# Letting the first eight attention units start on their own rows, with the latent rows rotated on GpSimd

### What is the reference?

```python
def mixer_gqa_mla(a, w_in, gqa_qn, gqa_kn, mla_qn, w_uq, mla_kvn, w_ukv, w_out, row_cs, col_cs, mla_cs):
    ...
    q_a, k_a, v_a, c_q, c_kv, k_r = jnp.split(a @ w_in, AB_SPLITS, axis=-1)
    q_a = axial_rotary(rms_norm(q_a.reshape(b, s, 2, 4, 64), gqa_qn), row_cs, col_cs)
    k_a = axial_rotary(rms_norm(k_a.reshape(b, s, 2, 64), gqa_kn), row_cs, col_cs)
    o_a = dense_blocked_attention(q_a, k_a, v_a, 64 ** -0.5)       # 8 heads, "GQA"
    q_m = (rms_norm(c_q, mla_qn) @ w_uq).reshape(b, s, 8, 64 + 32)
    q_m = concatenate([q_m[..., :64], apply_rotary(q_m[..., 64:], *mla_cs)])
    kv = (rms_norm(c_kv, mla_kvn) @ w_ukv).reshape(b, s, 8, 64 + 64)
    k_m = concatenate([kv[..., :64], broadcast(apply_rotary(k_r, *mla_cs))])
    o_m = dense_blocked_attention(q_m, k_m, kv[..., 64:], 96 ** -0.5)   # 8 latent heads, "MLA"
    return jnp.concatenate([o_a, o_m], axis=-1) @ w_out
```

### Which lines change?

The GQA rows no longer wait for the latent ones. Their inverse root is no longer multiplied into the q rows but into the scale and the bias of the exponentials. The squares move to ScalarE, the first tile's rotation ahead of the latent split, and the copy of kT to ScalarE. The rotation of the latent rows moves from VectorE to GpSimd, behind that engine's transfers. The latent heads are transposed through one bank (7) beside the units: at step i = 2 to 9 of the attention loop one set of four transposes (q heads at even steps, copied by ScalarE; k heads at odd ones, copied by VectorE). Chunk 10 is split before the copies of the input product, chunks 11 and 12 at steps 11 and 14 of the attention loop.

```diff
-Z_BANKS = ((0, 384), (384, 768), (768, ZW))
+Z_BANKS = ((0, 512), (512, 768), (768, ZW))
...
+        SPLIT_AT = (11, 14)
...
             post_gain(1)
             pool.dma_start(wr[:, :, :], kt_rows(moe_w_router[0])).then_inc(wr_in, 16)
+
+            steps = [0]
+
+            def link(ins):
+                steps[0] += 1
+                ins.then_inc(rope_step, 1)
+                pool.wait_ge(rope_step, steps[0])
+
+            def rotate(out, rows_, cos, sin, half, a, b):
+
+                pool.tensor_tensor(a, rows_, cos, ALU.mult)
+                lo, hi = slice(0, half), slice(half, 2 * half)
+                pool.tensor_tensor(b[..., lo], rows_[..., hi], sin[..., lo], ALU.mult)
+                link(pool.tensor_tensor(b[..., hi], rows_[..., lo], sin[..., hi], ALU.mult))
+                return pool.tensor_tensor(out, a, b, ALU.add)
+
+            mlC = table("mlC").rearrange("p (t n) -> p t n", t=T)
+            mlS = table("mlS").rearrange("p (t n) -> p t n", t=T)
+            spare = zqk.rearrange("p t n -> p (t n)")
+            hb = [P, T, MH, MR]
+            ma, mb = (spare[:, i * 512:(i + 1) * 512].rearrange("p (t h n) -> p t h n", t=T, h=MH) for i in range(2))
+            ka, kb, kro = (spare[:, 1024 + i * 64:1024 + (i + 1) * 64].rearrange("p (t n) -> p t n", t=T) for i in range(3))
+            pool.wait_ge(tab_in, 16)
+            pool.wait_ge(qk_ok, 1)
+            pool.wait_ge(sq_ok, 1)
+            link(rotate(kro, zl[:, :, ZKR - ZCQ:], mlC, mlS, MR // 2, ka, kb))
+            pool.wait_ge(qk_tr, 3)
+            pool.tensor_copy(km[:, :, :, MN:], kro.unsqueeze(2).to_broadcast(hb)).then_inc(mrow_ok, 1)
+            pool.wait_ge(up_ok, T)
+            rotate(qm[:, :, :, MN:], qm[:, :, :, MN:], mlC.unsqueeze(2).to_broadcast(hb),
+                   mlS.unsqueeze(2).to_broadcast(hb), MR // 2, ma, mb).then_inc(mrow_ok, 1)
...
-                    s = GQA_SCALE if u < N_GQA else MLA_SCALE
                     for t in range(T):
+                        s = hq[:, 0, u, t:t + 1] if u < N_GQA else MLA_SCALE
...
             pre(0)
-            ahead(C_UQ + 1)
+            ahead(C_UQ + 2)
 
             for t in range(T):
                 first_or_used(act, z_mm, 1, C_UQ - 1, t)
                 zb = ps[:, 3 * t:3 * t + 3, :]
                 copy(zl[:, t, :], zb[:, 2, 0:ZW - ZCQ]).then_inc(zl_ok, 1)
-                copy(zqk[:, t, 0:384], zb[:, 0, 0:384])
-                copy(zqk[:, t, 384:ZV], zb[:, 1, 0:ZV - 384])
-                copy(zv[:, t, :], zb[:, 1, ZV - 384:384]).then_inc(z_ok, 1)
+                copy(zqk[:, t, 0:ZK], zb[:, 0, 0:ZK])
+                copy(zqk[:, t, ZK:ZV], zb[:, 1, 0:ZV - ZK]).then_inc(z_ok, 1)
+                copy(zv[:, t, :], zb[:, 1, ZV - ZK:256])
             for t in range(T):
                 act.wait_ge(lat_gained, t + 1)
                 upper(latTh[:, :, t * P:(t + 1) * P], lat[:, :, t * P:(t + 1) * P], lat_hi)
 
             act.wait_ge(z_ok, T)
+            act.activation(sq, zqk, ACT.Square).then_inc(sq_ok, 1)
...
-            ahead(C_UQ + 2)
             for t in range(T):
                 first_or_used(act, up_mm, 1, C_UQ, t)
                 copy(qm[:, t, :, :].rearrange("p h n -> p (h n)").rearrange("p (b n) -> p b n", b=2),
                      ps[:, 2 * t:2 * t + 2, 0:384], hrs[:, t, 10:11]).then_inc(up_ok, 1)
-            ahead(C_UKV + 2)
             act.wait_ge(qk_tr, 3)
+            copy(kT.rearrange("p j n -> p (j n)"), bank(2)).then_inc(kT_ok, 1)
             for t in range(T):
                 first_or_used(act, up_mm, 2, C_UKV, t)
                 kv = pair(4 + 2 * t).rearrange("p (h n) -> p h n", h=MH)
                 copy(km[:, t, :, 0:MN], kv[:, :, 0:MN], hrs[:, t, 11:12])
                 copy(vm[:, t, :, :], kv[:, :, MN:], hrs[:, t, 11:12]).then_inc(up_ok, 1)
-            ahead(C_UKV + 3)
-            for b in range(4):
-                act.wait_ge(mla_tr, b + 1)
-                copy(qmT[0:MQ, 2 * b:2 * b + 2, :].rearrange("p h n -> p (h n)"), ps[0:MQ, b, :]).then_inc(mqT_ok, 1)
-            attention(0, N_U0, 2)
+
+            def heads_T(i):
+                if i in SPLIT_AT:
+                    ahead(C_UQ + 3 + SPLIT_AT.index(i))
+                b, kind = divmod(i - 2, 2)
+                if 0 <= b < 4 and kind == 0:
+                    act.wait_ge(mla_tr, 2 * b + 1)
+                    copy(qmT[0:MQ, 2 * b:2 * b + 2, :].rearrange("p h n -> p (h n)"), ps[0:MQ, 7, :]).then_inc(mqT_ok, 1)
+
+            attention(0, N_U0, 2, heads_T)
...
+                    if u < N_GQA:
+                        q = dve.tensor_tensor(snm[:, b, :], smax[:, b, :], hq[:, 1, u, :], ALU.mult)
+                    else:
+                        q = dve.tensor_scalar(snm[:, b, :], smax[:, b, :], -MLA_SCALE, None, ALU.mult)
+                    q.then_inc(sc_max, 1)
...
-            ahead(C_UQ + 1)
-
+            ahead(C_UQ + 2)
+
+            sa, sb_ = probs0[:, 0:2, :], probs0[:, 2, :]
+
+            def turned(t, first, heads, i):
+
+                n = heads * HD
+                src = zqk[:, t, first:first + n]
+                v5 = "p (h a f n) -> p h a f n"
+                cos = rot[:, 2 * i, t:t + 1, :].to_broadcast([P, heads, HD])
+                sinv = rot[:, 2 * i + 1, t, :].rearrange("p (a f n) -> p a f n", a=2, f=2)
+                s5 = src.rearrange(v5, h=heads, a=2, f=2)
+                b5 = sb_[:, 0:n].rearrange(v5, h=heads, a=2, f=2)
+                a_ = sa[:, t, 0:n]
+                dve.tensor_tensor(a_.rearrange("p (h n) -> p h n", h=heads),
+                                  src.rearrange("p (h n) -> p h n", h=heads), cos, ALU.mult)
+                for f in range(2):
+                    q = dve.tensor_tensor(b5[:, :, :, f, :], s5[:, :, :, 1 - f, :],
+                                          sinv[:, :, f, :].unsqueeze(1).to_broadcast([P, heads, 2, 16]), ALU.mult)
+                link(q)
+                return a_, sb_[:, 0:n]
+
+            def q_rows(t):
+                a_, b_ = turned(t, ZQ, NQ, 0)
+                return dve.tensor_tensor(qr[:, t, :], a_, b_, ALU.add)
+
+            def k_rows(t):
+                a_, b_ = turned(t, ZK, NKV, 1)
+                return dve.tensor_tensor(a_, a_, b_, ALU.add)
+
+            dve.wait_ge(z_ok, 1)
+            link(q_rows(0))
             for t in range(T):
                 dve.wait_ge(lat_tr, t + 1)
                 dve.tensor_tensor(lat[:, :, t * P:(t + 1) * P], bank(6 + t, 3 * P).rearrange("p (k n) -> p k n", k=3),
                                   of(gT[:, 48:51], P), ALU.mult).then_inc(lat_gained, 1)
+            link(k_rows(0))
             for t in range(T):
                 dve.wait_ge(lat_hi, t + 1)
                 at = (slice(None), slice(None), slice(t * P, (t + 1) * P))
                 lower(latTl[at], lat[at], latTh[at], lat_split)
 
-            dve.wait_ge(z_ok, T)
-            sq = xf[:, 0:T * ZV].rearrange("p (t n) -> p t n", t=T)
-            link(dve.tensor_tensor(sq, zqk, zqk, ALU.mult))
+            dve.wait_ge(sq_ok, 1)
             for t in range(T):
                 q = dve.tensor_reduce(hss[:, t, 0:10], sq[:, t, :].rearrange("p (h n) -> p h n", h=10), AX_X, ALU.add)
             link(q)
             dve.tensor_scalar(hss[:, :, 0:10], hss[:, :, 0:10], 1.0 / HD, None, ALU.mult).then_inc(hss_ok, 1)
-            ahead(C_UQ + 2)
-
-            sa, sb_ = probs0[:, 0, :], probs0[:, 1, :]
+            dve.wait_ge(z_ok, 2)
+            link(k_rows(1))
+            dve.wait_ge(hrs_ok, 1)
             for t in range(T):
-                for first, heads, i in ((ZQ, NQ, 0), (ZK, NKV, 1)):
-                    n = heads * HD
...
+                a3 = sa[:, t, 0:NKV * HD].rearrange("p (h n) -> p h n", h=NKV)
+                for u in range(2):
+                    q = dve.tensor_tensor(kr[:, t, :, u, :], a3, of(hrs[:, t, NQ:NQ + NKV], HD), ALU.mult)
+            link(q)
+            dve.sem_inc(k_rows_ok, 1)
+            q_rows(1).then_inc(qk_ok, 1)
+            for k, factor in ((0, GQA_SCALE), (1, -GQA_SCALE)):
+                q = dve.tensor_scalar(hq[:, k, :, :], hrs[:, :, 0:NQ].rearrange("p t h -> p h t"), factor, None, ALU.mult)
+                q.then_inc(hq_ok, 1)
             for t in range(T):
-                dve.wait_ge(qk_tr, t + 1)
+                dve.wait_ge(qk_tr, (1, 3)[t])
                 dve.tensor_copy(qT[:, :, t * P:(t + 1) * P], bank(t).rearrange("p (c n) -> p c n", c=4)).then_inc(qkT_ok, 1)
-            dve.wait_ge(qk_tr, 3)
-            dve.tensor_copy(kT.rearrange("p j n -> p (j n)"), bank(2)).then_inc(qkT_ok, 1)
...
+            dve.wait_ge(hq_ok, 2)
+
+            def heads_T(i):
+                if i in SPLIT_AT:
+                    ahead(C_UQ + 3 + SPLIT_AT.index(i))
+                b, kind = divmod(i - 2, 2)
+                if 0 <= b < 4 and kind == 1:
+                    dve.wait_ge(mla_tr, 2 * b + 2)
+                    dve.tensor_copy(kmT[0:MQ, 2 * b:2 * b + 2, :].rearrange("p h n -> p (h n)"), ps[0:MQ, 7, :]).then_inc(mkT_ok, 1)
+
```

(75 more changed lines are left out.)

### Where does the old version spend its time?

The page is one execution under the profiler, slowest core; times in us unless marked ns, Lnnn a source line. Parts: engine busy times, 40 slices in busy tenths (PEclk is TensorE's granted clock), DMA queues, the critical chain, the costliest instruction groups (busy, mean ns, idle before and its releaser), DMA issues.

```text
span 1818.8 us, 21467 instructions
## 1 busy us (share of the span) xinstructions
PE 1710.1 (94%) x8903; PEld 1441.4 (79%) x8903; DVE 1237.4 (68%) x1008; ACT 1040.5 (57%) x934; POOL 31.3 (2%) x39
## 2 busy tenths in 40 slices
PE   7698999997999799999999799999999999999996
PEld 6467999986887678778778799998887887887865
DVE  4755545456655488888888454544888888888884
ACT  4454444355444377677767343434777777776763
POOL 1000000000000010000000000000000000002000
PEclk9698999998999899999999899999999999999998
DMA  8703555553651199999999655556999999999960
GB/s 276 285 30 129 186 184 185 187 185 115 208 187 57 45 340 374 349 380 372 347 388 365 220 185 186 185 186 209 347 363 359 372 367 366 375 341 388 390 240 23
DMA packets 190494, 467.33 MB, mean 257 GB/s; under 512 B 7566, under 2 KB 7616, under 8 KB 190368
## 3 DMA queue, kind: packets, MB, share of 16 engines
q1 hardware_dynamic: 183472, 440.62, 68.3%
q0 software_dynamic: 5680, 20.75, 3.1%
q10 hardware_dynamic: 1216, 4.21, 0.6%
HBM read 449.82 MB, written 15.73 MB: 256 GB/s over the span
## 4 chain that ended last, share of the span: by engine, by line
PE 87%; DVE 6%; ACT 3%; issue 2%; DMA 2%; SPq 0%; ACTq 0%; DVEq 0%
PE ps L1299 27%; PE ps L1301 27%; PE ps L1300 27%; PE ps L1285 4%; DVE wlo L384 2%; PE ps L1582 1%; ACT whi L377 1%; PE ps L1357 1%; DVE xn L884 1%; DMA raw<-in_moe_w_gate 1%; DVE h L886 1%; DMA raw<-in_moe_w_down 1%; DVE arena L871 0%; DVE xTl L852 0%; DMA h<-in_x 0%
## 5 line engine op out<-in xcount | busy, mean ns | idle before, releaser
L384 DVE TENSOR_TENSOR wlo<-raw,whi 128x2048 fp32r<-128x2048 f32 (+1 forms) x422 | 955.6, 2270 | 427.8 <-ACT whi L377 426.8
L377 ACT ACTIVATE whi<-raw 128x2048 fp32r<-128x2048 f32 (+1 forms) x422 | 799.1, 1898 | 432.9 <-PE ps L1301 410.2
L1299 PE MATMUL ps<-wlo,fr_arena 128*128 128x512 f32 (+1 forms) x1428 | 572.7, 401 | 14.3 <-DVE fr_arena L852 6.1
L1301 PE MATMUL ps<-whi,fr_arena 128*128 128x512 f32 (+1 forms) x1428 | 566.2, 396 | 0.7 <-issue 0.7
L1300 PE MATMUL ps<-whi,fr_arena 128*128 128x512 f32 (+1 forms) x1428 | 566.2, 397 | 0.0
L1299 PEld LDWEIGHTS ps<-wlo,fr_arena 128*128 128x128 f32 x1428 | 270.0, 189 | 80.8 <-DVE wlo L384 9.6
L1301 PEld LDWEIGHTS ps<-whi,fr_arena 128*128 128x128 f32 x1428 | 270.1, 189 | 64.7
L1300 PEld LDWEIGHTS ps<-whi,fr_arena 128*128 128x128 f32 x1428 | 270.3, 189 | 60.6
L1299 PE MATMUL ps<-xTl,whi 128*128 128x256 f32 x896 | 255.6, 285 | 13.1 <-issue 10.7
L1300 PE MATMUL ps<-xTh,whi 128*128 128x256 f32 x896 | 255.3, 285 | 0.0
L1301 PE MATMUL ps<-xTh,wlo 128*128 128x256 f32 x896 | 255.3, 285 | 0.0
(11 more groups left out here) (179 smaller groups left out, 874.1 us busy)
## 6 DMA issues: line engine op xcount, KB each, us to landing
raw<-in_moe_w_gate SPq DMA_DIRECT2D x112, 1024.0 KB, 6.0
raw<-in_moe_w_up SPq DMA_DIRECT2D x112, 1024.0 KB, 6.3
raw<-in_moe_w_down SPq DMA_DIRECT2D x112, 1024.0 KB, 5.9
raw<-in_dil_w_qkv SPq DMA_DIRECT2D x18, 1024.0 KB, 5.2
raw<-in_ffn_w_gate SPq DMA_DIRECT2D x14, 1024.0 KB, 5.1
raw<-in_ffn_w_up SPq DMA_DIRECT2D x14, 1024.0 KB, 5.1
raw<-in_ffn_w_down SPq DMA_DIRECT2D x14, 1024.0 KB, 4.9
raw<-in_ple_w_gate SPq DMA_DIRECT2D x8, 1024.0 KB, 4.9
```

The costliest lines, as they stand in the source:

```text
L377: act.activation(whi[:, n % SPLIT, 0:w], raw[:, n % RAW, 0:w], ACT.Copy).then_inc(whi_ok, 1)
L384: dve.tensor_tensor(wlo[:, n % SPLIT, 0:w], raw[:, n % RAW, 0:w], whi[:, n % SPLIT, 0:w].bitcast(F32), ALU.subtract).then_inc(split_ok, 1)
L1299: pe.matmul(out_, lh, rl, start=start, stop=False, skip_group_check=True)
L1301: return pe.matmul(out_, ll, rh, start=False, stop=stop, skip_group_check=True)
```

### What were the times without the change?

| | us |
|---|---|
| median of 3 runs (lowest to highest) | 1821.14 (1812.67 to 1831.84) |
| profiled execution | 1820.59, span 1818.8 |
| last input matmul ends (chain) | 45.7 |
| latent rows rotated on VectorE | 69.33 to 72.6 |
| heads' transposes start, scores of the first unit start | 72.74, 79.64 |
| last value product of the 16 units ends, next product starts | 126.7, 127.66 |

### What did the forecast say?

The prediction took a serial VectorE chain to bound the kernel between input product and attention, and TensorE the attention from about 90 us. Its terms, -4.5 + 4.1 + 4 = +3.6 us on 1821, gave 1823 us, range 1811 to 1833.

### What happened to the run time?

The edit saved 0.55% of the run time.

The changed kernel takes 1811.55 us (median of 20 runs, 1806.63 to 1817.34) against 1821.41 us (1811.89 to 1831.84) before: a ratio of 0.9945, with a 95% interval from 0.9928 to 0.9962. It is some 10 us faster. The profiled execution spans 1804.4 us, 14.4 less than before; it is the fastest of the 20 (1806.63 us), so its pair with the profile before overstates the gain by some 4 us.

The account below looks back on a forecast made before the run.

Parts of the forecast that it names:

- all behind the attention is unchanged: Everything after the attention: the forecast's sum has no term for it, so no change was counted there.
- the rotation waits behind the cleared rows: Ahead of the attention: GpSimd held by the clearing, latent rotation starts about 72.5, takes 5.5 us; 4.5 us gained.
- The first scores: Start of the attention: with work taken off the VectorE chain alone, they could start near 61 instead of 79.64.
- The clearing: Row buffers ahead of GpSimd's rotation: later loads of chunks 16 and 17 give their clearing up to 2.5 us.
- seven sets of head transposes join a pipeline bound by TensorE: Attention loop: seven further sets of four transposes join TensorE-bound units, costing 7 x 0.58 = 4.1 us.
- the splits inside the loop: Attention loop, chunks 11 and 12: pipeline hides about half of each split, some 2 us lost each, 4 in all.
- the local sum: Attention terms together: -4.5 + 4.1 + 4 = +3.6 us, or nothing measurable in 1821.

### Why was the prediction wrong?

**The outcome.** The forecast was 1823 us, practically no change, from 1811 to 1833. The time was 1811.55 us against 1821.41: inside the range, but clearly faster, by 0.55%, where a small loss of 3.6 us had been summed up. The main cause of the gain is outside the attention. The change allocates a table of 128 bytes per partition (`hq`) ahead of the two arenas, and this moves `fr_arena`, from which TensorE loads the blocks that it holds in the expert stage. The 512-column matmuls there then start 0.2290 us apart instead of 0.2333, and over the 4284 of the whole kernel that is 18.4 us. Four runs show it. The kernel before with only the unused table took 1800.89 us against 1819.68. With only `fr_arena` moved by 128 bytes it took 1803.72 against 1824.72. The changed kernel with the table behind the arenas lost the gain: 1826.53 us, a ratio of 1.0032 to the kernel before, spacing 0.2333 again. And with `fr_arena` moved by 192 bytes the spacing was 0.227.

**The step that failed: all behind the attention is unchanged.** The sum had terms for the attention alone and put the rest of the kernel, some 1690 us, at nothing without giving a reason. It had weighed waits and order of work, but the new table changed the operands' places for all later stages. From the first expert's rows to the last gathers the profiled execution took 981.8 us instead of 1000.4. By the matmuls recorded there 14.6 of these 18.6 us are the spacing; the rest isn't explained and is within what single executions differ by (981.79 to 988.47 us over five kernels with `fr_arena` moved by 128 bytes, whose mean is 15.1 us below that of the two with it at its old place). That the time still fell inside the range is luck: the attention lost 6.6 us more than forecast, and the part behind it gained what had no term at all.

**Right: the rotation waits behind the cleared rows.** It was forecast that GpSimd would be held until the row buffers are cleared, so that the rotation starts near 72.5, and TensorE with it until 79. The trace has the rotation from 73.75 to 79.5 (5.8 us, forecast 5.5) and the first unit's transposes at 80.65 instead of 83.63: 3.0 us gained, forecast 4.5. The first scores, which need the GQA rows alone, started at 62.19 us, forecast 61, and TensorE then idled for 13.87 us ahead of the first head transposes. With GpSimd's wait for the cleared rows put behind its rotation, these transposes came at 65.95 instead of 79.56, and the kernel took 1794.5 us. So 13.6 us of gain were kept back by this one wait. The clearing was to be up to 2.5 us shorter, as two chunk loads come later. From its last issue to the transfer behind it took 26.08 us instead of 26.23, and it ended 0.7 us earlier mainly as it began 0.6 earlier.

**Right: seven sets of head transposes join a pipeline bound by TensorE.** Forecast 4.1 us; the seven on the chain behind the first take 1.02 + 1.02 + 3 x 0.57 + 2 x 0.44 = 4.6 us. The first ones are longer because TensorE ran at 1.2 GHz there: its granted clock was 0.50 from 80 to 90 us, where it was busy throughout, after it had been busy for 0.44 of the 10 us from 70 to 80. The Trainium skill, "TensorE: Matmul & The Clock Gate" (Part 1), describes the clock gate by which an engine that has idled starts at the lower clock; the trace agrees. The forecast had no term for this clock: from the first unit's transposes to the eighth's the changed kernel took 5.35 us more than the kernel before, 0.7 more than the sets.

**Mis-sized: the splits inside the loop.** They were put at 2 us each, on the ground that the pipeline would hide half. They cost 3.9 each. From the eighth unit's transposes to the product behind the attention the kernel before takes 23.50 us, the changed kernel 31.32, and the changed kernel with both splits moved to the first two steps of the attention loop 23.50 again. At the first split (ScalarE 1.80 us) TensorE waits for a copy that stands behind it on ScalarE. At the second VectorE can't take the maxima of the next unit until ScalarE has written the high part (1.81 us) and it has written the low part itself (2.29 us). TensorE idles for 4.5 us more by this, and most of the other 3.3 us are matmuls that take longer at a lower granted clock behind the idle time (0.83 from 110 to 120 us, against 1.00 with the splits moved). With the measured sizes the local sum is -3.0 + 5.35 + 7.8 = +10.2 us, which is by how much the attention ended later. That is one pair of executions. The end of the attention came at 123.6 to 128.5 us in four kernels that have the attention of before, and at 138.1 and 139.2 in the two with the new one.

### What carries over to other kernels?

Before the sum of a change is believed, look at what it allocates: a small tile in the middle of the allocation order moves every later tile, and TensorE's spacing can depend on where its weights lie. When a stage that wasn't touched changes its speed, compare the start-to-start distance of its matmuls in both traces, and test an unused pad alone. Work given to an idle engine inherits all the waits that stand ahead of it in that engine's program. And work put into a pipeline that one engine bounds can cost more than the idle time that it makes, as the engine may run at a lower clock behind it (here some 3 of 7.8 us).

### What did the runs show of the hardware?

**The place of TensorE's weights.** With `fr_arena` at its old place the spacing is 0.2333 us, 128 bytes further 0.2290 and 192 bytes further 0.227. Counted up from the allocations, if each starts at a multiple of 32 bytes behind the four constants that begin GpSimd's timeline, these places are 192, 64 and 128 bytes past a multiple of 256; that count is an estimate. The recorded durations of the loads from `fr_arena` hardly differ (188 to 189 ns in all of them); only the distance of the matmuls does. The Trainium skill, "TensorE: Matmul & The Clock Gate" (Part 2, "Step-by-step: what each phase is for"), says that TensorE reads streamed data and weights through two independent ports, so that loading the next weights takes no read bandwidth from the running matmul. In these runs the matmuls' spacing does depend on where the weights lie, by up to 0.006 us a matmul. Why these places differ, and whether the reads by TensorE or the writes into `fr_arena` by ScalarE and VectorE matter, stays open; no run varied the place of the streamed operand either.

**GpSimd beside VectorE.** With the two splits moved to the first two steps of the attention loop, they run beside GpSimd's rotation. A GpSimd instruction of 128x32 that takes 0.26 us in the changed kernel then took 2.31, until VectorE's subtraction of a chunk was done. The timeline of VectorE and GpSimd of that run:

```profile
73.31 2.53 DVE L391 TENSOR_TENSOR wlo<-raw,whi 128x2048 fp32r<-128x2048 f32 x1 [2.34 <-ACT whi L384]
73.35 0.34 POOL L539 TENSOR_TENSOR arena<-arena,tab 128x64 f32<-128x64 f32 x1
73.64 2.31 POOL L541 TENSOR_TENSOR arena<-arena,tab 128x32 f32<-128x32 f32 x1
75.77 0.68 DVE L946 TENSOR_REDUCE smax<-ps 128x2 f32<-128x512 f32 x1
75.92 0.24 POOL L542 TENSOR_TENSOR arena<-arena,tab 128x32 f32<-128x32 f32 x1
```

GpSimd came free at 75.95, just after VectorE's instruction ended at 75.84. The Trainium skill, "SBUF — State Buffer" (Summary: rules for kernel authors), says that of a VectorE instruction with two inputs in SBUF and a GpSimd instruction that reads SBUF, the later one waits until the first is done; for this pair the timeline agrees. GpSimd's instruction before it, recorded 0.04 us behind VectorE's start, wasn't held (0.34 us), while VectorE's took 2.53 us against a mean of 2.27. That would fit if GpSimd's had in fact come first, which the records don't show.
